# The order of weight cuts, of the sums and of the gate matrices at the head of each expert pair

## What was changed

At the head of each pair, the products of the small expert's gate weights (units 6 and 7 of the pair) now come ahead of put_turned, and fold ahead of the wait for put_out and of clear_y. ScalarE copies both sums one after the other, then does put_out, and cuts units 8 and 9 only after it. These two cuts are now made at the top of the loop body; those of the later steps keep their place in the order, only on the other side of the loop's edge. The cut of the next pair's first unit, on ScalarE and on VectorE, moves from ahead of gather_hi and gather_lo to behind them.

```diff
--- before.py
+++ after.py
@@ -788,6 +788,7 @@
 
                 r = ROUNDS * pair
                 if not first:
+                    cut(MOE0, r)
                     act.wait_ge(units_done, pair_unit(pair - 1, PAIR_UNITS - 3))
                     for b in range(2):
                         y_hi(0, b)
@@ -803,13 +804,13 @@
                     cut(MOE0 + i, r)
                 large_thi(pair, 0)
                 sums_of(0, pair_unit(pair, 5))
+                sums_of(1, pair_unit(pair, 7))
                 put_out(pair)
-                cut(MOE0 + 8, r)
-                sums_of(1, pair_unit(pair, 7))
-                cut(MOE0 + 9, r)
                 with act.Fori(1, STEPS) as s:
                     c, rs = MOE0 - 4, r + 2 * s
                     unit = pair_unit(pair, 12 * s - 4)
+                    for i in range(2):
+                        cut(c + i, rs)
                     small_silu(pair, s - 1)
                     for i in range(2, 5):
                         cut(c + i, rs)
@@ -823,14 +824,13 @@
                     large_thi(pair, s)
                     cut(c + 11, rs)
                     sums_of(1, unit + 9)
-                    for i in range(12, 14):
-                        cut(c + i, rs)
+                for i in range(2):
+                    cut(MOE0 + PAIR_UNITS - 4 + i, r)
                 small_silu(pair, STEPS - 1)
                 for i in range(2):
                     cut(MOE0 + PAIR_UNITS - 2 + i, r)
                 small_thi(pair, STEPS - 1)
                 if not final:
-                    cut(MOE0 + PAIR_UNITS, r)
                     gather_hi(pair + 1)
 
             gather_hi(0)
@@ -1878,14 +1878,14 @@
                 for i in range(2):
                     small_in(MOE0 + 4 + i, r, B_UB, i)
                 large_t(pair, 0)
+                for i in range(2):
+                    small_in(MOE0 + 6 + i, r, B_GB, i)
                 if not first:
                     pe.wait_ge(h_added, 4 * pair)
                 put_turned(pair)
-                for i in range(2):
-                    small_in(MOE0 + 6 + i, r, B_GB, i)
+                fold(pair, 0)
                 pe.wait_ge(put_now, 2 * pair + 2)
                 clear_y(TILES)
-                fold(pair, 0)
                 with pe.Fori(1, STEPS) as s:
                     c, rs = MOE0 - 4, r + 2 * s
                     for i in range(2):
```

## The computation

```python
def swiglu(h, w_gate, w_up, w_down):
    a = jnp.einsum('bsd,df->bsf', h, w_gate)
    b = jnp.einsum('bsd,df->bsf', h, w_up)
    return jnp.einsum('bsf,fd->bsd', jax.nn.silu(a) * b, w_down)

def moe_swiglu(h, router, w_gate, w_up, w_down):
    logits = jnp.einsum('bsd,de->bse', h, router).astype(jnp.float32)
    vals, idx = lax.top_k(logits, TOP_K)            # 2 of 8
    gates = jax.nn.softmax(vals, axis=-1)
    combine = jnp.sum(jax.nn.one_hot(idx, N_EXPERTS, dtype=jnp.float32) * gates[..., None], axis=-2)
    y = jnp.zeros_like(h)
    for e in range(N_EXPERTS):
        y = y + combine[..., e:e + 1].astype(h.dtype) * swiglu(h, w_gate[e], w_up[e], w_down[e])
    return y
```

## Where the time went without the edit

| | |
|---|---|
| time, median of 3 runs | 1437.3 us (1437.12 to 1437.46) |
| the profiled execution | 1437.3 us, span 1435.5 us |
| PE busy | 1386.6 us (97%) |
| DVE busy | 1125.5 us (78%) |
| ACT busy | 966.8 us (67%) |
| DMA | 433.19 MB, mean 302 GB/s |
| line 514, ACT cut, x403 | 766.8 us busy, mean 1913 ns |
| line 878, DVE cut, x403 | 912.7 us busy, mean 2286 ns |
| granted TensorE clock | 0.998 |

### One profiled run, no edit

The page is one execution under the profiler, slowest core; times in us unless marked ns, Lnnn a source line. Parts: engine busy times, 40 slices in busy tenths (PEclk is TensorE's granted clock), DMA queues, the critical chain, the costliest instruction groups (busy, mean ns, idle before and its releaser), DMA issues.

```text
span 1435.5 us, 18808 instructions
## 1 busy us (share of the span) xinstructions
PE 1386.6 (97%) x6673; PEld 1089.5 (76%) x6673; DVE 1125.5 (78%) x970; ACT 966.8 (67%) x904; POOL 13.7 (1%) x26
## 2 busy tenths in 40 slices
PE   9999999999999999999999999999999999999996
PEld 7888888888788787777787777778777778777774
DVE  6575544544656699999998899998999999999997
ACT  6555434344545578788777777887788777777876
POOL 1100000000000000000000000000000000000000
PEclk9999999999999999999999999999999999999999
DMA  9813555555450099999999999999999999999993
GB/s 357 306 58 132 205 177 192 187 177 194 157 174 2 17 385 395 395 393 393 400 354 348 394 393 392 394 382 337 380 387 393 394 399 350 358 388 393 394 396 147
DMA packets 184148, 433.19 MB, mean 302 GB/s; under 512 B 7066, under 2 KB 8265, under 8 KB 184112
## 3 DMA queue, kind: packets, MB, share of 16 engines
q1 hardware_dynamic: 182064, 426.80, 81.0%
q0 software_dynamic: 1888, 5.78, 1.3%
q10 hardware_dynamic: 160, 0.14, 0.0%
HBM read 431.60 MB, written 1.09 MB: 301 GB/s over the span
## 4 chain that ended last, share of the span: by engine, by line
PE 76%; DVE 11%; issue 8%; ACT 5%; DVEq 0%; ACTq 0%
PE ps L1419 19%; PE ps L1421 19%; PE ps L1420 19%; DVE wlo L878 9%; ACT whi L514 4%; PE ps L1853 3%; PE ps L1825 2%; PE ps L1826 2%; PE ps L1548 1%; PE ps L1750 1%; PE ps L1521 1%; PE ps L1426 1%; PE ps L1814 1%; PE ps L1815 1%; PE ps L1787 1%
## 5 line engine op out<-in xcount | busy, mean ns | idle before, releaser
L878 DVE TENSOR_TENSOR wlo<-raw,whi 128x2048 fp32r<-128x2048 f32 (+1 forms) x403 | 912.7, 2286 | 210.9 <-ACT whi L514 208.3
L514 ACT ACTIVATE whi<-raw 128x2048 fp32r<-128x2048 f32 (+1 forms) x403 | 766.8, 1913 | 221.5 <-PE ps L1421 207.7
L1419 PE MATMUL ps<-whi,xhi 128*128 128x512 f32 (+1 forms) x880 | 346.0, 393 | 4.9 <-DVE wlo L878 2.4
L1421 PE MATMUL ps<-whi,xlo 128*128 128x512 f32 (+1 forms) x880 | 342.3, 389 | 0.0
L1420 PE MATMUL ps<-wlo,xhi 128*128 128x512 f32 (+1 forms) x880 | 341.7, 388 | 0.0
L1419 PEld LDWEIGHTS ps<-whi,xhi 128*128 128x128 f32 x880 | 165.3, 188 | 42.3 <-DVE wlo L878 5.8
L1421 PEld LDWEIGHTS ps<-whi,xlo 128*128 128x128 f32 x880 | 165.2, 188 | 34.4
L1420 PEld LDWEIGHTS ps<-wlo,xhi 128*128 128x128 f32 x880 | 165.3, 188 | 32.6
L1814 PE MATMUL ps<-whi,xhi 128*128 128x512 f32 x392 | 159.2, 406 | 7.0 <-DVE wlo L878 4.8
L1815 PE MATMUL ps<-wlo,xhi 128*64 128x512 f32 x392 | 154.3, 394 | 0.0
L1419 PE MATMUL ps<-whi,thi 128*128 128x512 f32 x320 | 127.3, 398 | 0.0
(11 more groups left out here) (248 smaller groups left out, 1083.5 us busy)
## 6 DMA issues: line engine op xcount, KB each, us to landing
raw<-in_moe_up SPq DMA_DIRECT2D x112, 1024.0 KB, 8.2
raw<-in_moe_gate SPq DMA_DIRECT2D x112, 1024.0 KB, 8.4
raw<-in_moe_down SPq DMA_DIRECT2D x112, 1024.0 KB, 8.4
raw<-in_ffn_up SPq DMA_DIRECT2D x14, 1024.0 KB, 5.1
raw<-in_ffn_gate SPq DMA_DIRECT2D x14, 1024.0 KB, 5.1
raw<-in_ffn_down SPq DMA_DIRECT2D x14, 1024.0 KB, 4.8
raw<-in_dil_w_in SPq DMA_DIRECT2D x10, 1024.0 KB, 5.1
raw<-in_swa_w_in SPq DMA_DIRECT2D x4, 1024.0 KB, 17.8
```

Source lines behind the costliest of these rows:

```text
L514: act.activation(whi[:, c % CUT, 0:span(c)], raw[:, c % RAW, 0:span(c)], ACT.Copy).then_inc(hi_ready, 1)
L878: dve.tensor_tensor(wlo[:, c % CUT, 0:n], raw[:, c % RAW, 0:n], whi[:, c % CUT, 0:n].bitcast(F32), ALU.subtract).then_inc(lo_ready, 1)
L1419: pe.matmul(dst, ahi, bhi, start=start, stop=False)
L1421: return pe.matmul(dst, alo, bhi, start=False, stop=stop)
```

## Forecast, written ahead of the run

The prediction took TensorE to set the pace in the expert stage, stopped by late weight cuts. Edges of 6.6 us and heads of 11.4 us summed to 18 us, giving 1455 us, between 1448 and 1460; slower was given 0.95.

## Timing with the edit

The kernel now needs 1.6% more time.

| | before | after |
|---|---|---|
| time, median | 1437.38 us | 1460.16 us (1459.84 to 1460.37) |
| ratio, 95% interval | | 1.016 (1.0146 to 1.0172) |
| span of the profiled execution | 1435.5 us | 1457.5 us |
| PE busy | 1386.6 us | 1393.7 us |
| DVE, ACT busy | 1125.5, 966.8 us | 1125.7, 965.9 us |

The kernel became slower by 1.6%, 22.8 us, which is just above the stated range. VectorE and ScalarE do the same work; what grew is the time in which TensorE waits, and its busy time grew as well, by 7.1 us. The execution that was profiled took 1459.38 us; the four that the median is taken from took 1459.84 to 1460.37. One more execution ran in a slower state, at a mean clock of 0.554 and in 2284.08 us, and is left out.

What follows compares the result with a forecast made beforehand.

Steps and rivals of the forecast that it cites:

- Which unit waits, and where: Expert stage: TensorE sets the pace, hardly waits (about 17 us from 700 to 1400 us), and nothing later returns lost time.
- The edges: Three passages between pairs: first unit's cut some 1.2 us late, second's about another 1 us; 2.2 us each, 6.6 us.
- The heads: Four pair starts: unit 8's cut waits for put_out; 2.7 us each, perhaps 3.3 in the first, 11.4 us in all.
- The step that failed: Whole kernel: the delays at three edges and four pair starts were summed to 18 us, giving 1455 us.
- The loop's edge: Edge of the loop on ScalarE: expected to cost nothing, as the cuts around it have slack.
- The strongest way to the other side: Following steps' waits up to 0.7 us absorb delays, earlier fold shortens small expert's chain: stays 1437 us; within 0.2% given 0.03.

## Review

### Why the prediction had the waits right and its sum too low

**The main cause.** The kernel became 22.8 us slower because the change moves weight cuts (a unit's high part on ScalarE, then its low part on VectorE) behind other work in the queues of ScalarE and VectorE, and TensorE, which sets the pace in the expert stage, stands still until their low parts come. At the four heads, the starts of the expert pairs, the cut of the pair's unit 8 waits behind put_out, ScalarE's copies of the selection matrices; at the three edges between pairs the cut of the next pair's first unit waits behind the gather copies. Heads and edges cost 18.6 us in this way, and a lower TensorE clock behind some of the stops about 4 us (3.9 us came back when the stops were filled with unused matmuls). With the cut of unit 8 brought forward again the kernel took 1446.17 us and not 1460.16; the loop's edge on ScalarE, put back in the same edit, changed nothing by itself (1460.22 us). With the edges alone put back, TensorE's lag, the start of the same piece of work less its start in the kernel before, no longer grew at any of them.

**Which unit waits, and where: right.** I said that TensorE had no slack in this stage and that nothing later gives a delay back. In the two traces the lag of TensorE grows only at heads, edges and in the last two units, and is flat to within 0.1 us over all loop steps in between.

**The edges: right in total, 6.6 us forecast.** I had counted a wait of 1.2 us for the first unit and 1 us for the second at each. They cost 2.5, 2.2 and 2.0 us, 6.7 in all. At the first the wait was 1.69 us, since ScalarE began the cut 0.56 us after the last gather copy and not 0.1 us after it; at the other two it was 1.16 and 1.01 us. The kernel before with only this part of the change took 1443.47 us in its profiled execution, 6.2 us more than the kernel before, with a mean clock of 0.999; it had been 0.6 us ahead of it at the first edge.

**The heads: nearly right, 11.4 us forecast.** Apart from the clock they cost 3.5 us in the first pair and 2.8 us in each of the others, 11.9 us. I had 3.3 and 2.7, by the reckoning that put_out holds the cut back and TensorE reaches unit 8 no later than before. The second half of that is not quite so. With unit 8's cut brought forward the heads still cost 1.2, 0.45, 0.42 and 0.44 us, in the trace of pair 1 partly a wait of 0.2 us for the low part of unit 7, which TensorE wants earlier with units 6 and 7 ahead of put_turned. In the changed kernel this is hidden under the longer delay: at the head of pair 1 TensorE is through with clear_y 0.7 us later than the lag up to there accounts for, and waits 2.05 us more, 2.75 in all.

**The step that failed: the sum ended with the stops themselves.** The forecast priced a stop at its length and took full speed behind it, so it came to 1455 us with 1460 at the top, and the kernel took 1460.16. Behind some of the stops the granted clock fell from 1.00 to 0.50, from 2.4 to 1.2 GHz, for 3.4 us, and matmuls of 512 columns started 0.42 us apart in place of 0.23. That costs 1.6 us each time, twice in the profiled execution: at the head of pair 1, and near the end, behind a wait of 1.95 us that the kernel before has too, where it kept the full clock in its profiled execution. Why the change should bring on that second dip is not shown. The sum for that execution is 11.9 + 6.7 + 3.2 (clock) + 0.2 (ahead of the stage) = 22.0 us, and the span grew by 22.0. The four executions of the median had mean clocks of 0.995 and 0.996 against 0.997 in the profiled one, and took 0.5 to 1.0 us longer.

The runs show the term by itself. With four unused matmuls in each stop at the heads and ahead of the last two units, 1.9 us of extra work that TensorE did while it would have stood still, the mean granted clock rose from between 0.994 and 0.997 to 0.999 in each execution, and the time fell to 1456.28 us, by 3.9 us. That lies within 1.3 us of the forecast of 1455, so what the forecast had left out is mainly this term.

The Trainium skill bears on this in "TensorE: Matmul & The Clock Gate", section "Part 1: The HAM clock gate": the array's clock has two levels, 1.2 and 2.4 GHz, the lower is the default, and what it looks at runs free of the kernel's own start, so that the point of a switch varies between runs. This case's traces agree as far as they go: only 1.00 and 0.50 are granted in them, and of the four equal stops of 2.05 us at the heads, only that of the second pair was followed by a dip in the changed kernel, and those of the first and third in the kernel with the same order of work and another loop edge.

**The loop's edge: right.** I expected it to cost nothing. With the two cuts of each step put back on the other side of the loop's edge, in the same order, the kernel took 1460.22 us against 1460.16.

**The strongest way to the other side did not come about.** The waits of up to 0.7 us in the loop steps did not shrink: from 700 to 1400 us they are 13.2 us in 18 places after and 13.1 in 18 before. VectorE is as late as TensorE behind a head, since its own cuts come from the same late queue: at the head of pair 1 its cut of unit 8 started at 764.8 us and not at 754.4, 10.4 us later, where TensorE's lag rose to 10.6. So it gets no lead from which to catch up. Nor did the earlier fold shorten the small expert's chain: at the same head ScalarE's copy of the folded sum came behind the cuts of units 8 and 9, at 766.47 us and not at 758.40, 8.1 us later, where TensorE's lag had been 6.25 us ahead of the head.

### What to carry to other kernels

Where one engine feeds another through a chain of two, count for each item the moment at which the last engine wants it, go back by the whole chain (here 1.9 + 2.3 us), and let nothing that waits for the last engine stand ahead of it in a feeding queue. When a change makes a TensorE that is nearly always busy stand still for about two microseconds, add to the stop a share of a clock dip (here 1.5 to 1.6 us for each dip, and a dip behind half of the stops at the heads), and expect it to vary between runs and with changes elsewhere. If such a stop can't be avoided, unused matmuls that end before the awaited operand comes can win the dip back; if they run over, as with nine in place of four (1463.72 us), they cost more than they save.

### What the runs showed of the hardware

- Of 12 stops of 2.05 to 2.06 us at the heads (three kernels with four each, one profiled execution of each), six were met by a fall of the granted clock to 0.50. Of the 18 stops of 1.0 to 1.7 us at the edges (six kernels) none was, and of the eight stops of 1.67 us ahead of the first gather one. The stop of 1.95 us ahead of the last two units was followed by one in four of six profiled executions.
- Each of these 11 dips lasted 3.4 us in the records and cost 1.5 to 1.6 us. They began between 0.2 us before the first matmul behind the stop (1236.42 and 1236.63 us, with the edges put back) and 1.2 us after it (768.40 and 767.16 us, in the changed kernel).
- The kernel before had no dip in its profiled execution, but in others its mean clock was lower: the one at 0.995 took 1441.05 us, where five of the same series at 0.999 took 1436.67 to 1436.97. The fall to 0.50 in the last 2.6 to 6 us of every profiled execution is not counted as a dip here.
- Giving back 6.7 us of stops at the edges brought only 3.9 us (1460.16 to 1456.28), while the dips rose from two in the changed kernel's profiled execution to five in that one's. Why it met the dips more often was not tried.
- A matmul of 256 columns in plain float32 ran as two recorded matmuls that started 0.22 us apart, 0.43 us in all, while one of 512 columns in fp32r starts 0.23 us behind the last.
